# Expert weights in quarters instead of halves, each with its own release

**Trace summary.** One profiled execution on the slowest core, in us unless ns is written; L12 is line 12 of the kernel. 1 busy time (PEld: TensorE's weight loads), 2 busy tenths in 40 slices (PEclk: granted clock), 3 DMA queues, 4 the chain that ended last, 5 costly groups with the idle time before them and its releaser, 6 DMA issues. The chain is left out here.

```text
span 3428.7 us, 37322 instructions
## 1 busy us (share of the span) xinstructions
PE 2938.1 (86%) x12832; PEld 1906.0 (56%) x12832; DVE 1341.5 (39%) x2369; ACT 794.0 (23%) x1393; POOL 513.7 (15%) x604
## 2 busy tenths in 40 slices
PE   6999888898998999699876888887587986888886
PEld 4888664476856888477653333333365843333333
DVE  4776575664117675612231111111458822111112
ACT  3332323343313322222220000000325711000000
POOL 0111140005400011131301111111310000111110
PEclk9999999758999999899977999998698997999997
DMA  4666421101223566411026999999010024999997
GB/s 162 220 220 220 155 98 50 37 0 63 97 103 137 196 214 236 152 50 49 25 94 238 400 400 403 397 401 358 29 62 1 0 100 175 404 402 396 402 401 291
DMA packets 117463, 671.63 MB, mean 196 GB/s; under 512 B 16398, under 2 KB 20878, under 8 KB 51984
## 3 DMA queue, kind: packets, MB, share of 16 engines
q1 hardware_dynamic: 77456, 542.37, 40.6%
q0 software_dynamic: 33600, 104.90, 8.7%
q10 hardware_dynamic: 6336, 23.50, 1.8%
HBM read 672.52 MB, written 24.38 MB: 203 GB/s over the span
## 5 line engine op out<-in xcount | busy, mean ns | idle before, releaser
L811 PE MATMUL bank<-big 128*64 128x512 f32 x1040 | 482.8, 609 | 105.5 <-DMA big<-in_w 103.8
L814 PE MATMUL bank<-big 128*64 128x512 f32 x1040 | 485.0, 611 | 0.0
L1792 DVE TENSOR_TENSOR big<-big,bank 64x512 f32<-64x512 f32 x65 | 44.9, 692 | 919.0 <-ACT big L1229 919.0
L811 PEld LDWEIGHTS bank<-big 128*64 128x64 f32 x1040 | 139.0, 140 | 418.6 <-issue 416.5
L826 PE MATMUL bank<-big 128*64 128x512 f32 x1040 | 288.8, 707 | 44.4 <-DVE big L1796 44.4
L1524 DVE SCALAR_TENSOR_TENSOR tabs<-tabs,tmp 128x1024 f32<-128x1024 f32 x160 | 193.2, 1222 | 175.3 <-DMA tabs<-in_wm 174.4
L537 PE MATMUL bank<-act_low 128*128 128x512 f32 (+1 forms) x480 | 166.1, 363 | 47.9 <-POOL u_split L2081 25.5
L2096 POOL DMA_DIRECT2D tabs<-in_wm x160 | 84.8, 530 | 743.2 <-DVE tabs L1524 742.4
L826 PEld LDWEIGHTS bank<-big 128*64 128x64 f32 x1040 | 83.4, 160 | 201.1 <-issue 199.7
L537 PE MATMUL bank<-u_split,w_high 128*128 128x512 f32 x448 | 179.1, 400 | 8.2 <-ACT w_high L1089 8.2
L537 PE MATMUL bank<-act_high,w_high 128*128 128x512 f32 x438 | 175.7, 401 | 10.8 <-POOL u_split L2118 10.8
(11 more groups left out here) (339 smaller groups left out, 5408.4 us busy)
## 6 DMA issues: line engine op xcount, KB each, us to landing
big<-in_w SPq DMA_DIRECT2D x402, 1024.0 KB
slot<-in_w SPq DMA_DIRECT2D x100, 1024.0 KB, 4.8
tabs<-in_wm POOLq DMA_DIRECT2D x160, 512.0 KB, 4.8
slot<-in_wd SPq DMA_DIRECT2D x16, 1408.0 KB, 6.8
big<-yb ACTq DMA_DIRECT2D x20, 512.0 KB, 4.8
rows<-big ACTq DMA_DIRECT2D x10, 512.0 KB, 2.6
lat<-in_x SPq DMA_DIRECT2D x1, 2048.0 KB, 9.5
out<-lat SPq DMA_DIRECT2D x4, 512.0 KB, 3.2
```

Of the source, the lines that this page charges most:

```text
L811: ga = nc.tensor.matmul(bank[0][lo, :], xT[:, 4 * c + k, :], wslot[c][:, k * EF:(k + 1) * EF], **flags)
L814: mm = nc.tensor.matmul(bank[0][hi, :], xT[:, 4 * c + k, :], wslot[2 + c][:, k * EF:(k + 1) * EF], **flags)
L1792: nc.vector.tensor_tensor(hmul[MB:2 * MB, :], hsil[MB:2 * MB, :], bank[0][MB:2 * MB, :], ALU.mult).then_inc(q["h_ready"], 1)
```

**Old kernel.**

| | before |
|---|---|
| measured runs, us | 3430.12 (median), 3426.12 and 3430.6 |
| profiled execution, us | 3430.5 |
| its span, us | 3428.7 |
| TensorE, busy | 2938.1 us, 86% |
| weight loads into TensorE, busy | 1906.0 us, 56% |
| VectorE, ScalarE, GpSimd, busy | 39%, 23%, 15% |
| HBM read over the span | 672.52 MB |
| of it by SyncE's queue | 542.37 MB |
| granted clock over the span | 0.907 |

**Task.**

```python
D_MODEL, N_EXPERTS, D_FF_EXPERT, MOE_BLOCK, TOP_K = 1024, 32, 512, 64, 2
...
    xb = x_pad[row_tok].reshape(n_blocks, MOE_BLOCK, D)

    def expert_block(args):
        xblk, e = args
        return (jax.nn.silu(xblk @ w1[e]) * (xblk @ w3[e])) @ w2[e]

    yb = lax.map(expert_block, (xb, block_exp)).reshape(R, D)
    out = jnp.zeros((T + 1, D), yb.dtype).at[row_tok].add(yb * row_gate[:, None].astype(yb.dtype))
    return out[:T]
```

**Patch.** Each of the six 1 MB slots becomes two of 512 KB, one quarter of a matrix in each, in the same memory. A transfer then brings 512 KB, 4 KB from one contiguous place for each of the 128 partitions where it was 8 KB. A load of w1 and the load of w3 beside it count on one semaphore. Every quarter has a release of its own: `up` signals after each two products of w1 and w3, and `out` after each quarter of w2. The order of the products is the same, and the bytes are the same. To have semaphores for this, some that each layer had for itself are shared by both layers, with counts that go on in the second layer; that part of the diff is left out here.

```diff
@@ -248,7 +248,7 @@
         assert att2 <= FT * S and KT * SC <= ring_at[0]
         h_high, h_low = flat[1][:, 0:KT * SC].rearrange("p (k t) -> p k t", k=KT), u2_low
 
-        wslot = [part(2048 * c, [2048]) for c in range(6)]
+        wslot = [part(1024 * c, [1024]) for c in range(12)]
         m0 = 6 * 2048
         xg = part(m0, [D])
         xT = part(m0 + D, [KT, MB])
@@ -320,14 +320,15 @@
         mrg_ready = sem("mrg_ready")
 
         routing = {n: sem(n) for n in ("lg_full", "lg_copied", "logits", "gexp_in", "gexp", "eexp_in", "eexp", "onehot", "counts", "nblk", "starts", "cmp",
-                                       "exp_row", "expert", "ranks", "tab_in", "tab_full", "table")}
+                                       "exp_row", "expert", "ranks", "tab_in", "tab_full", "table",
+                                       "xt_tr", "xt_cp", "xt_out", "y_last", "got0", "got1", "sum_ready", "sum_tr", "sum_read")}
 
         moe = [routing | {n: sem(f"{n}_{l}") for n in
-                          ("xt_tr", "xt_cp", "xt_out", "gathered", "xt_full", "xt_ready", "gate_full",
-                           "up_full", "sg_ready", "h_ready", "htp_full", "ht_ready", "y_ready", "y_written", "y_last", "got0", "got1",
-                           "sum_ready", "sum_tr", "sum_read", "w2_done")} for l in range(2)]
-        mload = [[sem(f"mload{c}_{l}") for c in range(6)] for l in range(2)]
-        mdone = [[sem(f"mdone{c}_{l}") for c in range(2)] for l in range(2)]
+                          ("gathered", "xt_full", "xt_ready", "gate_full",
+                           "up_full", "sg_ready", "h_ready", "htp_full", "ht_ready", "y_ready", "y_written",
+                           "w2_1", "w2_2", "w2_3", "w2_done")} for l in range(2)]
+        mload = [[sem(f"mload{c}_{l}") for c in range(8)] for l in range(2)]
+        mdone = [[sem(f"mdone{c}_{l}") for c in range(3)] for l in range(2)]
         stored = sem("stored")
 
         block = ctx.enter_context(nc.Block())
@@ -444,37 +445,37 @@
             def stream_experts(l):
 
                 q = moe[l]
-                w1 = d["w1"].rearrange("l e (p h k) f -> (l e) h p k f", h=2, p=P)
-                w3 = d["w3"].rearrange("l e (p h k) f -> (l e) h p k f", h=2, p=P)
-                w2 = d["w2"].rearrange("l e (p h k) f -> (l e) h p k f", h=2, p=P)
-
-                ORDER = (0, 2, 1, 3, 4, 5)
+                w1 = d["w1"].rearrange("l e (p h k) f -> (l e) h p k f", h=4, p=P)
+                w3 = d["w3"].rearrange("l e (p h k) f -> (l e) h p k f", h=4, p=P)
+                w2 = d["w2"].rearrange("l e (p h k) f -> (l e) h p k f", h=4, p=P)
 
                 def load(c, e, wanted=None):
-                    dst = wslot[c].rearrange("p (k f) -> p k f", k=4 if c < 4 else 2)
-                    src = (w1, w3, w2)[c // 2][bass.ds(e + l * NE, 1), c % 2].rearrange("e p k f -> (e p) k f")
-                    sp.dma_start(dst, src, cond=wanted).then_inc(mload[l][c], 16)
+
+                    for w, slot_of in ((w1, c), (w3, 4 + c)) if c < 4 else ((w2, 4 + c),):
+                        dst = wslot[slot_of].rearrange("p (k f) -> p k f", k=2 if c < 4 else 1)
+                        src = w[bass.ds(e + l * NE, 1), c % 4].rearrange("e p k f -> (e p) k f")
+                        sp.dma_start(dst, src, cond=wanted).then_inc(mload[l][c], 16)
 
                 def up(b):
                     e = sp.value_load(exp_i[0:1, bass.ds(b, 1)], min_val=0, max_val=NE - 1)
-                    for c in ORDER[:4]:
-                        sp.wait_ge([mdone[l][0], q["gate_full"], mdone[l][1], q["up_full"]][c], b)
+                    for c, done in enumerate(mdone[l] + [q["up_full"]]):
+                        sp.wait_ge(done, b)
                         load(c, e)
 
                 def down(b):
                     e = sp.value_load(exp_i[0:1, bass.ds(b, 1)], min_val=0, max_val=NE - 1)
-                    sp.wait_ge(q["w2_done"], b)
-                    for c in ORDER[4:]:
-                        load(c, e)
+                    for c, done in enumerate(("w2_1", "w2_2", "w2_3", "w2_done")):
+                        sp.wait_ge(q[done], b)
+                        load(4 + c, e)
 
                 sp.wait_ge(phase_done, 4 * (5, 10)[l])
-                for c in ORDER:
+                for c in range(8):
                     load(c, 0)
                 sp.wait_ge(q["expert"], l + 1)
                 last = sp.value_load(exp_i[0:1, TABW:TABW + 1], min_val=2, max_val=NBMAX - 1)
                 e0 = sp.value_load(exp_i[0:1, 0:1], min_val=0, max_val=NE - 1)
-                for c in ORDER:
-                    sp.wait_ge(mload[l][c], 16)
+                for c in range(8):
+                    sp.wait_ge(mload[l][c], 32 if c < 4 else 16)
                     load(c, e0, wanted=e0 > 0)
                 up(1)
                 down(1)
@@ -803,30 +804,27 @@
                     pe.wait_ge(q["xt_ready"], b + 1)
                     if not first:
                         pe.wait_ge(q["h_ready"], b)
-                    for c in range(2):
-                        pe.wait_ge(mload[l][c], 16 * (b + 2))
-                        pe.wait_ge(mload[l][2 + c], 16 * (b + 2))
-                        for k in range(4):
-                            flags = dict(start=(c == 0 and k == 0), stop=(c == 1 and k == 3))
-                            ga = nc.tensor.matmul(bank[0][lo, :], xT[:, 4 * c + k, :], wslot[c][:, k * EF:(k + 1) * EF], **flags)
-                            if k == 3:
-                                ga.then_inc([mdone[l][0], q["gate_full"]][c], 1)
-                            mm = nc.tensor.matmul(bank[0][hi, :], xT[:, 4 * c + k, :], wslot[2 + c][:, k * EF:(k + 1) * EF], **flags)
-                        mm.then_inc([mdone[l][1], q["up_full"]][c], 1)
+                    for c in range(4):
+                        pe.wait_ge(mload[l][c], 32 * (b + 2))
+                        for k in range(2):
+                            flags = dict(start=(c == 0 and k == 0), stop=(c == 3 and k == 1))
+                            ga = nc.tensor.matmul(bank[0][lo, :], xT[:, 2 * c + k, :], wslot[c][:, k * EF:(k + 1) * EF], **flags)
+                            if c == 3 and k == 1:
+                                ga.then_inc(q["gate_full"], 1)
+                            mm = nc.tensor.matmul(bank[0][hi, :], xT[:, 2 * c + k, :], wslot[4 + c][:, k * EF:(k + 1) * EF], **flags)
+                        mm.then_inc(q["up_full"] if c == 3 else mdone[l][c], 1)
 
                 def out(b, first=False):
 
                     pe.wait_ge(q["ht_ready"], b + 1)
                     if not first:
                         pe.wait_ge(q["y_ready"], b)
-                    for c in range(2):
+                    for c in range(4):
                         pe.wait_ge(mload[l][4 + c], 16 * (b + 2))
-                        for k in range(2):
-                            for n, half in enumerate((lo, hi)):
-                                mm = nc.tensor.matmul(bank[4][half, :], hT[:, 2 * c + k, :],
-                                                      wslot[4 + c][:, k * D + n * 512:k * D + (n + 1) * 512],
-                                                      start=(c == 0 and k == 0), stop=(c == 1 and k == 1))
-                    mm.then_inc(q["w2_done"], 1)
+                        for n, half in enumerate((lo, hi)):
+                            mm = nc.tensor.matmul(bank[4][half, :], hT[:, c, :], wslot[8 + c][:, n * 512:(n + 1) * 512],
+                                                  start=(c == 0), stop=(c == 3))
+                        mm.then_inc(q[("w2_1", "w2_2", "w2_3", "w2_done")[c]], 1)
 
                 def spread_h(b):
                     pe.wait_ge(q["h_ready"], b + 1)
```

More of the change, by code:

```diff
@@ L292, in program @@
         loaded = sem("loaded")
-        lru_loaded, dft_loaded, wr_loaded = sem("lru_loaded"), sem("dft_loaded"), sem("wr_loaded")
+        small_loaded, dft_loaded = sem("small_loaded"), sem("dft_loaded")
         wload = [sem(f"wload{s}") for s in range(2)]
@@ L502, in _ @@
             for t in range(LT):
-                sp.wait_ge(moe[1]["sum_read"], t + 1)
+                sp.wait_ge(moe[1]["sum_read"], TT + t + 1)
                 sp.dma_start(d["out"][:, :, t * P:(t + 1) * P], lat[:, :, t * P:(t + 1) * P]).then_inc(stored, 16)
@@ L740, in moe_layer @@
                 q, nt = moe[l], TILES_OF[l]
-                pe.wait_ge(wr_loaded, 16 * (l + 1))
+                pe.wait_ge(small_loaded, 16 * (l + 2))
                 for k in range(KT):
@@ L755, in rows @@
                     if t > 0:
-                        pe.wait_ge(q["xt_cp"], t)
+                        pe.wait_ge(q["xt_cp"], TT * l + t)
                     for k in range(KT):
@@ L856, in moe_layer @@
                 for t in range(nt):
-                    pe.wait_ge(q["sum_ready"], t + 1)
+                    pe.wait_ge(q["sum_ready"], TT * l + t + 1)
                     if t > 1:
-                        pe.wait_ge(q["sum_read"], t - 1)
```

(23 more changed lines are left out.)

**Effect.** The kernel now needs 0.63% more time.

| | before | after |
|---|---|---|
| measured runs, median, us | 3430.12 | 3449.56 |
| lowest and highest, us | 3426.12 and 3433.11 | 3446.16 and 3455.94 |
| ratio to before, 95% interval | | 1.0063 (1.0051 to 1.0074) |
| profiled execution and its span, us | 3430.5, 3428.7 | 3449.56, 3447.8 |
| TensorE busy, share of the span | 86% | 86% |

The kernel became slower by 0.63%. The forecast was 3490 us with a range that began at 3400 us: the direction was right, the size three times too large.

What follows compares the result with a forecast made beforehand. The prediction took the transfer engines to bound the expert streams: 88 us for shorter pieces over 65 blocks, 84 less the ends, cut to about two thirds, plus 60 us. Forecast 3490 us, between 3400 and 3525.

Steps and rivals of the forecast that it cites:

- The transfers set the pace: In the two expert streams the transfer engines bound the time: weights' queue 94.1% plus gathers and scatters 6.9%, together 101%.
- Earlier releases buy nothing in the steady state: In the expert streams, releasing quarters earlier only issues loads into queues already full, so it gains nothing in the steady state.
- the rival by which earlier releases fill the dip: Mid-block rate dip is a too shallow queue; earlier releases return 0.7 us a block, 48 us, ending at 3380; chance faster 0.25.
- The price of short pieces: In the weights' loads, more and shorter pieces cost 3.6 engine-microseconds per 1 MB, 1.35 us a block, 88 us over 65 blocks.
- the danger: The expert outputs' stream at layer 0's end was short and paced by waits, which may overstate the cost; about two thirds taken.
- 4 us at the ends: At each layer's end, last products behind the last arrival are a quarter, not a half: about 1.8 us saved, 4 in all.

**Why the prediction had the direction and not the size.**

**The main cause.** The kernel is slower because the weights come in pieces of 4 KB instead of 8 KB while the transfer engines set the pace; it lost 19 us where the prediction added 60. With pieces of 4 KB alone, in six transfers a block as before, released as before and laid out compactly, the kernel took 3450.13 us against 3430.29 (ratio 1.0054, 1.0037 to 1.0071), and a block of layer 0 took 16.93 us instead of 16.65. The change as it was made lost 0.40 us a block in layer 0 and 0.48 in layer 1, 25.9 us in all. The pieces explain 0.28 of each; that there are twelve transfers instead of six goes with about 0.1 more in layer 0 (with twelve transfers and pieces of 8 KB the kernel took 3436.27 us, ratio 1.0018, and a block 16.79 and 16.32 us in layers 0 and 1). The rest is small in layer 0. In layer 1 it is 0.2 us, and about half of that went away when the quarters were laid out compactly (16.70 us a block instead of 16.81). About 3.5 us of the loss came back at the start of the two layers.

**The transfers set the pace: right.** The shares of the two queues in the middle of layer 0 added up to 101.0% before and 102.8% after, and the block times went with the rate of the weights' queue: 399 GB/s with 16.65 us, 387 with 16.93, 384 with 17.05, 364 with 18.36 (layer 0).

**Earlier releases buy nothing in the steady state: right in layer 0, wrong in layer 1 after the change.** Releasing the first half of w2 early in the kernel before gave 3429.09 us, ratio 0.9992 (0.9983 to 1.0001), and the dip in the transfer rate in the middle of each block stayed (down to 262 GB/s), as it did after the change, with every quarter released by itself (268 GB/s); so the rival by which earlier releases fill the dip, and make the kernel faster, did not hold. But the changed kernel with the coarse releases of before took 3465.80 us, 16 us more than with the releases by quarters. Its trace shows the same block in layer 0 and a longer one in layer 1 (17.15 against 16.81 us), at nearly the same share of the queue (97.4 against 97.6%) and a lower rate, 374 against 384 GB/s. The finer releases are worth something there, and the share gives no sign of a queue that ran empty.

**The price of short pieces: this is the step that failed.** The prediction took it from the expert outputs read back at the end of layer 0, 512 KB a transfer in pieces of 4 KB, at 370 GB/s: 3.6 engine-microseconds more for each 1 MB (2^20 bytes) and 1.35 us a block. In the weights' queue itself, 2000 to 2200 us, 74.02 MB took 95.7% of 200 us after the change, 43.4 engine-microseconds for each 1 MB, where 75.17 MB had taken 94.1%, 42.0. That is 1.4 instead of 3.6, or 0.5 us a block, of which 0.40 shows in layer 0's block time. A short stream of twelve transfers was a bad scale for a queue that is kept full. Its ramp at the start and the end is only a part of it, as the middle of that stream before the change shows, 2388 to 2400 us (queue: packets, MB, share):

```profile
q10 hardware_dynamic: 1184, 4.33, 95.5%
```

This is 378 GB/s, 44.4 engine-microseconds for each 1 MB, still 2.4 more than the 42.0 of the weights' queue; why that stream is slower than the weights in pieces of the same length is not shown. The prediction saw the danger and took off a third, 60 us in place of 84; that third was a guess with no row behind it, and it was far too little: the blocks lost 25.9 us. The price is a matter of the layout, too: with the same 4 KB pieces in six transfers of 1 MB, but two pieces for a partition that stand 8 KB apart in HBM, the kernel took 3538.76 us, 109 us more than before, and laid out compactly 3450.13.

**4 us at the ends: not found; some 3.5 us at the start instead.** The prediction let the kernel wait for its last half of w1 and w3 and then work 3.65 us, half of which a quarter would save. In layer 0 the last `up` (the products with w1 and w3) before the change waits for no weights at all: its products start 0.43 us apart from 2366.43 to 2372.87 us, so there was nothing to shorten. In layer 1 it does wait, 1.33 us for the second half before and 0.56 us for the last quarter after:

```profile
3385.38 0.61 PE L811 MATMUL bank<-big 128*64 128x512 f32 x1 [1.33 <-DMA big<-in_w]
```

```profile
3406.53 0.64 PE L811 MATMUL bank<-big 128*64 128x512 f32 x1 [0.56 <-DMA big<-in_w]
```

No time was saved by it. The last block's step is shorter than a usual one by nearly the same amount before and after (15.29 against 16.65 us and 15.66 against 17.05 in layer 0, 15.26 against 16.33 and 15.87 against 16.81 in layer 1), and from the last block's product to the first row read back the trace has 16.02 us before and 15.96 after in layer 0, 17.21 and 17.14 in layer 1. What was not foreseen is the start: the way from the first to the third block got shorter by 2.5 us in layer 0 and 1.0 in layer 1. With quarters and the coarse releases of before it was still shorter by 1.7 and 0.9 us, so the earlier release is the smaller part of this gain.

The Trainium skill says in "DMA: Bandwidth & Descriptors", section "Rules for kernel authors", that bandwidth is best with 128 partitions and at least 1 MiB in a transfer. The runs agree in direction and put a size to it for a queue that is kept full: halving the transfers to 512 KB, on 64 partitions each, cost 0.18% of the time. Shortening the pieces from 8 KB to 4 KB, in transfers of 1 MB to 128 partitions, cost 0.54%.

**Still open.** Why the late releases slow layer 1 alone, why the layout of the quarters matters a little in layer 1 and not in layer 0, and what in the quarters shortens the start, no run here shows. Pieces of 8 KB in a compact layout were not run, so 0.28 us a block is the price of the length against the layout of before. That the dip in each block is the gather's is suggested by its place in time alone.

**What to carry to other kernels.**

In this kernel, whose transfer engines are busy all through a stage, finer transfers won 3.5 us at the start of the two stages and lost 25.9 us in the blocks behind it, since the price of short pieces falls on every byte of a stage. Take such a price from a queue that is as full as the one in question; a short burst elsewhere in the trace showed it at two and a half times its size. Before a matrix is cut finer, look at where its pieces then lie in HBM: 1 MB transfers in 4 KB pieces cost 20 us with one layout and 109 us with another.

**What the runs showed of the hardware.**

Transfers of 1 MB in 4 KB pieces ran at 364 GB/s in layer 0 when a transfer took every second 4 KB of the matrix, and at 387 GB/s when its pieces made up one contiguous megabyte; both have 256 pieces, and the products read the same slots. The quarters of 512 KB hardly minded in layer 0, where one 4 KB piece in every 16 KB ran at 384 GB/s and compact quarters at 385; in layer 1 (3000 to 3350 us) it was 384 and 387. The Trainium skill, "DMA: Bandwidth & Descriptors", section "Latency and other measured facts", tells of HBM row pitches of 512 KiB and more that slow copies between HBM tensors down, calls the mechanism an inference, and advises a padded pitch or contiguous tiles. The rows here lie 16 KB apart, and a loss by layout was measured at that pitch as well, in one of the two ways of cutting and hardly in the other.

Twice as many transfers of half the size, on 64 partitions each and with the pieces kept at 8 KB, left the rate of the full queue at 395 GB/s where it was 399.
